# An eight-core decoder layer: slots with ScalarE's score copy first and the gating one slot later, tables behind three units, output projections further apart

### Which function is being tuned?

```python
hp = layer_norm(ALPHA * hp + 0.5 * swiglu(hp, ffn1_w_up, ffn1_w_down), ln1_g, ln1_b)
mp, kp, vp, sp = prompt_mixers(hp, ...)       # sliding-window attention and retention, one projection w_in
merged = sigmoid(ga) * (o_attn @ w_attn_out) + sigmoid(gb) * (r @ w_ret_out)
mp = merged @ w_o                             # r = head_group_norm(o_ret) * silu(gr)
hp = layer_norm(ALPHA * hp + mp, ln2_g, ln2_b)
hp = layer_norm(ALPHA * hp + 0.5 * swiglu(hp, ffn2_w_up, ffn2_w_down), ln3_g, ln3_b)
```

### What does the change do?

1. Start: three up units stand ahead of the two table matmuls on PE and ACT; PE waits for ACT's copies of the tables right behind the matmuls.
2. The projection of the sampled rows moves from slot 2 to the prologue, ahead of the fourth ct chunk, with banks 7 and 0; the transpose of the last tile follows after that chunk.
3. Slots: ACT begins with the copy E, then oa(s-2), on(s-2), qkT(s-1), ct; rT(s-2) stands after four of the eight exps. So `on`, `oa` and POOL's r are one slot later than before. PE goes scores, qkT(s-1), ct, proj_qk, rT(s-2), U(s-1), rs(s-1), PT(s-1), proj_vr, ro(s-1), proj_v, PV(s-1). On DVE rot stands ahead of scm and S. The buffer qk is doubled. In the state slots the first state stands ahead of proj_qk and the other three right behind it.
4. mT has a third buffer, for group 4, at an address that the sampled scores used; POOL waits there for p_sPV.
5. POOL's gate loop: wo is loaded after gate 6, kwT and vwn after gate 8, the third DMA into vwn and its wait stand after gate 14.
6. Output projections: WO_AT loses one entry, and from group 1 on two or three gates lie between any two; behind the gates three up units (NINT = 16) lie between them; ACT's cast hb comes after 512 columns of gates or two units instead of after one.

The core of the diff:

```diff
-NINT = 8
+NINT = 16
-WO_AT = [10, 12, 13, 15, 17, 19, 21, 23, 26, 29, 31, 34, 37, 39]
+WO_AT = [11, 13, 15, 17, 19, 21, 23, 26, 29, 31, 34, 37, 39]
-SMP_SLOT = 2
+SMP_SLOT = 0
...
             for s in range(16):
+                if s >= 2:
+                    pool_r(e, s - 2)
+                e.wait_ge(sem("d_rot"), s + 1)
+                e.tensor_tensor(out=qk[s % 2][:, :, 0:64], in0=rA[:, :, 0, :], in1=rB[:, :, 1, :], op=ALU.add)
...
-                    if i == 3:
-                        pool_gn(e, 15)
-                        e.dma_start(out=kwT[:], in_=ckT).then_inc(sem("ld_kw"), 16)
-                        e.dma_start(out=vwn[:], in_=cvr).then_inc(sem("ld_vw"), 16)
-                        e.wait_ge(sem("st_vn"), 16)
-                        e.wait_ge(sem("ld_vw"), 16)
...
+            for u in range(3 * (NT - done) + 4):
                 o.append(("up", u))
+                if u % 3 == 2 and done < NT:
+                    o.append(("hT", done - 1))
+                    o.append(("wo", done))
+                    done += 1
...
             for s in range(16):
+                b0 = (s - ST_SLOT) * 4
                 pe_scores(e, s)
                 if s >= 1:
                     pe_qkT(e, s - 1)
-                    pe_U(e, s - 1)
                 for _ in CT_SLOT[s]:
                     pe_ct(e, nct)
                     nct += 1
-                if s >= 1:
-                    pe_rs(e, s - 1)
+                if b0 >= 0:
+                    pe_state(e, s, b0)
+                pe_proj_qk(e, s)
+                if b0 >= 0:
+                    pe_state(e, s, b0 + 1)
+                    pe_state(e, s, b0 + 2)
+                    pe_state(e, s, b0 + 3)
                 if s >= 2:
                     pe_rT(e, s - 2, 4)
...
             for s in range(16):
                 act_E(e, s)
+                if s >= 2:
+                    act_oa(e, s - 2)
+                    act_on(e, s - 2)
...
             for s in range(16):
                 dve_E(e, s, own)
+                dve_rot(e, s)
                 if s >= 1:
                     dve_scm(e, s - 1)
                     dve_S(e, s - 1)
-                dve_rot(e, s)
...
                     if late is not None:
-                        act_hb(e, 1, late)
-                        late = None
+                        wait -= GROUPS[GORD[i][0]][1]
+                        if wait <= 0:
+                            act_hb(e, 1, late)
+                            late = None
```

More of the change, by code:

```diff
@@ L322, in build_nc @@
         E = [Z.alloc("E", [128, 8, 128], F32) for _ in range(2)]
-        qk = Z.alloc("qk", [128, 8, 128], BF16)
+        qk = [Z.alloc("qk", [128, 8, 128], BF16) for _ in range(2)]
         qkT = Z.alloc("qkT", [128, 8, 128], BF16)
@@ L664, in pool_m @@
             e.wait_ge(sem("d_mb"), v + 1)
-            if g >= 2 and dt == 0:
+            if g in (2, 3) and dt == 0:
                 e.wait_ge(sem("p_wo"), TILES_OF[g - 2][-1] + 1)
-            e.tensor_tensor(out=mT[g % 2][:, dt, 0:n], in0=ma[v % 2][:, 0:n], in1=tb[v % 2][:, 0:n], op=ALU.add).then_inc(sem("g_m"), 1)
+            if g == 4 and dt == 0:
+                e.wait_ge(sem("p_sPV"), 1)
+            e.tensor_tensor(out=mT[g][:, dt, 0:n], in0=ma[v % 2][:, 0:n], in1=tb[v % 2][:, 0:n], op=ALU.add).then_inc(sem("g_m"), 1)
         def pool_gates(e):
@@ L865, in pe_qkT @@
             for i in range(8):
-                ins = e.transpose(out=psT16[5][:, i * 128:(i + 1) * 128], in_=qk[:, i, :], identity=identb[:])
+                ins = e.transpose(out=psT16[5][:, i * 128:(i + 1) * 128], in_=qk[k % 2][:, i, :], identity=identb[:])
             ins.then_inc(sem("p_qkT"), 1)
@@ L1074, in pe_prog @@
         def pe_prog(e):
+            for u in range(3):
+                pe_unit(e, 0, u)
             e.wait_ge(sem("ld_set"), 16 * 7)
@@ L1259, in act_prog @@
         def act_prog(e):
+            for u in range(3):
+                act_unit(e, 0, u)
             e.wait_ge(sem("set_p"), 1)
@@ L1264, in act_prog @@
             e.copy(out=biasx[:], in_=ps[:, 7, 0:128]).then_inc(sem("set_done"), 1)
-            for u in range(NU):
+            for u in range(3, NU):
                 act_unit(e, 0, u)
@@ L1275, in act_prog @@
             nct = 0
-            for n in range(4):
+            for n in range(5):
                 if n == 3:
                     act_hb(e, 0, NT - 1)
+                    e.wait_ge(sem("p_smp"), 1)
+                    e.copy(out=smp[:].rearrange("p a b -> p (a b)"), in_=ps[:, 7, :]).then_inc(sem("a_smp"), 1)
+                    e.wait_ge(sem("p_kvs"), 1)
+                    e.copy(out=kvs[:], in_=ps[0:NS, 0, 0:256]).then_inc(sem("a_kvs"), 1)
+                if n == 4:
+                    act_hT(e, 0, NT - 1, 6 + (NT - 1) % 2)
                 act_ct(e, nct)
                 nct += 1
-            act_hT(e, 0, NT - 1, 6 + (NT - 1) % 2)
-            act_ct(e, nct)
-            nct += 1
             for s in range(16):
                 act_E(e, s)
+                if s >= 2:
+                    act_oa(e, s - 2)
+                    act_on(e, s - 2)
                 if s >= 1:
@@ L1349, in act_prog @@
                 elif what == "wo":
-                    late = i
+                    late, wait = i, 512
                 elif what == "hT":
@@ L1358, in act_prog @@
                     if late is not None:
-                        act_hb(e, 1, late)
-                        late = None
+                        wait -= 256
+                        if wait <= 0:
+                            act_hb(e, 1, late)
+                            late = None
             for u in range(NINT, NU):
```

112 lines of the change are left out of this document (49 added, 63 removed).

### Where does the old version spend its time?

The page is one execution under the profiler, slowest core; times in us unless marked ns, Lnnn a source line. Parts: engine busy times, 40 slices in busy tenths (PEclk is TensorE's granted clock), DMA queues, the critical chain, the costliest instruction groups (busy, mean ns, idle before and its releaser), DMA issues.

```text
span 1645.3 us, 23200 instructions; the slowest of 8 cores (1628.4 to 1645.3 us)
## 1 busy us (share of the span) xinstructions
PE 1483.0 (90%) x8351; PEld 782.1 (48%) x8351; DVE 677.6 (41%) x1165; ACT 400.7 (24%) x925; POOL 283.8 (17%) x308
## 2 busy tenths in 40 slices
PE   4999999999999777877887989887899999999996
PEld 2555555544444333444443434554365555554442
DVE  0222222245555566665542455544422222225554
ACT  1111111111224555554342222222211111110000
POOL 2000001011111232222232222221010111101111
PEclk9999999999999788887788999998999999999998
DMA  9393335022494000000129211223154555332331
GB/s 154 58 148 58 58 58 84 28 79 90 125 188 115 7 6 6 6 16 29 50 58 194 60 65 65 77 65 104 51 98 90 113 109 112 91 111 92 112 110 61
DMA packets 45808, 131.68 MB, mean 80 GB/s; under 512 B 5496, under 2 KB 9344, under 8 KB 44896
## 3 DMA queue, kind: packets, MB, share of 16 engines
q0 software_dynamic: 16448, 54.05, 21.0%
q1 hardware_dynamic: 29248, 76.14, 14.2%
HBM read 154.20 MB, written 32.09 MB: 113 GB/s over the span
## 4 chain that ended last, share of the span: by engine, by line
PE 78%; DVE 9%; ACT 4%; issue 4%; DMA 3%; POOL 0%; DVEq 0%; SPq 0%; ACTq 0%; POOLq 0%
PE ps L750 37%; PE ps L780 20%; PE ps L928 4%; PE ps L1041 4%; PE ps L819 2%; PE ps L1010 2%; PE ps L1005 2%; DVE xm L1414 2%; DVE xm L1411 1%; ACT on L1226 1%; PE ps L1021 1%; PE ps L762 1%; DMA Jm<-cset 1%; DMA vwn<-cvr 1%; PE ps L1026 1%
## 5 line engine op out<-in xcount | busy, mean ns | idle before, releaser
L750 PE MATMUL ps<-hT,wup 128*128 128x512 bf16 (+2 forms) x3520 | 617.2, 338 | 0.0
L750 PEld LDWEIGHTS ps<-hT,wup 128*128 128x128 bf16 x3520 | 344.6, 98 | 271.8 <-issue 3.3
L780 PE MATMUL ps<-wdn,actT 128*128 128x512 bf16 (+1 forms) x1496 | 325.9, 379 | 2.5 <-DVE actT L1385 2.5
L1385 DVE TENSOR_TENSOR actT<-sg,ps 128x512 bf16<-128x512 f32 (+2 forms) x220 | 128.5, 584 | 465.1 <-ACT sg L1166 465.1
L1166 ACT ACTIVATE sg<-ps 128x512 f32<-128x512 f32 (+2 forms) x220 | 113.3, 515 | 497.9 <-PE ps L750 494.4
L780 PEld LDWEIGHTS ps<-wdn,actT 128*128 128x128 bf16 (+1 forms) x1496 | 144.7, 97 | 176.6 <-issue 3.9
L570 POOL TENSOR_TENSOR mvt<-mvt,cst 128x1 f32<-128x1 f32 x51 | 58.9, 1155 | 502.1 <-DVE mvt L1403 502.1
L1396 DVE SCALAR_TENSOR_TENSOR xr<-ps,xr 128x1024 f32<-128x1024 f32 (+1 forms) x34 | 41.6, 1224 | 136.3 <-PE ps L780 136.3
L1010 PE MATMUL ps<-hT,gw 128*128 128x512 bf16 (+2 forms) x320 | 67.6, 359 | 11.6 <-ACT tb L1257 11.6
L1005 PE MATMUL ps<-hT,gw 128*128 128x512 bf16 (+2 forms) x320 | 65.0, 349 | 13.9 <-ACT ta L1253 13.5
L928 PE MATMUL ps<-w1b,hT 128*128 128x512 bf16 x256 | 74.7, 457 | 0.0
(11 more groups left out here) (180 smaller groups left out, 1338.6 us busy)
## 6 DMA issues: line engine op xcount, KB each, us to landing
wup<-f1u POOLq DMA_DIRECT2D x22, 512.0 KB, 7.2
wup<-f2u POOLq DMA_DIRECT2D x22, 512.0 KB, 6.6
xr<-xp SPq DMA_DIRECT2D x16, 512.0 KB, 4.0
res<-xr SPq DMA_DIRECT2D x16, 512.0 KB, 3.0
xm<-res SPq DMA_DIRECT2D x16, 512.0 KB, 3.2
res<-xm SPq DMA_DIRECT2D x16, 512.0 KB, 2.6
xr<-res SPq DMA_DIRECT2D x16, 512.0 KB, 3.6
yp<-xr SPq DMA_DIRECT2D x16, 512.0 KB, 2.6
```

The lines of the kernel that those rows point to most:

```text
L750: ins = e.matmul(ps[:, b + half, 0:n], lhsT=wup[(j + 2) % 6][:, kc, half, :], rhs=hT[g][:, kc, :], start=(kc == 0), stop=(kc == 7))
L780: ins = e.matmul(ps[0:n, 2 * (i % 3) + dh, :], lhsT=actT[g][:, j, lc:lc + n], rhs=wdn[:, j, dh * 512:(dh + 1) * 512], start=(j == 0), stop ...
L1385: e.tensor_tensor(out=actT[g][:, j, :], in0=sg[u % 3][:, 0:n], in1=ps[:, 2 * pair_of(f, u) + 1, 0:n], op=ALU.mult).then_inc(sem("d_act"), 1)
```

### What were the times without the change?

| | us |
|---|---|
| median of 3 runs | 1643.91 (1643.04 to 1645.19) |
| the profiled execution, its own time | 1647.02 |
| its span (core 3, the slowest) | 1645.3 |
| spans of the 8 cores | 1628.4 to 1645.3, granted clock 0.947 to 0.958 |
| PE busy in the span | 1483.0 (90%) |
| DVE, ACT, POOL busy | 677.6, 400.7, 283.8 |

### What did the forecast say?

PE was taken to bound the feed-forward networks, a ring of waits through ACT, DVE and PE the slots. From 1647.0, -4.3 +4.6 -72 +5 -43 gave 1537, less 3.1 for the profiled execution 1534 us, range 1503 to 1583.

### What happened to the run time?

The kernel now needs 6.9% less time.

| | before | changed |
|---|---|---|
| median, us | 1644.6 (first three runs 1643.9) | 1531.8 |
| time as a ratio | 1 | 0.9313 (95% interval 0.9295 to 0.9332) |
| span of the profiled execution | 1645.3, core 3 | 1529.5, core 7 |
| granted clocks of the cores | 0.947 to 0.958 | 0.981 to 0.989 |

Predicted were 1534 us, between 1503 and 1583. One correction to the description of the kernel: group 3 has 256 columns, not 512; no number rested on it.

A forecast was written before the change was run, and what follows sets the result against it.

The forecast's parts named there:

- Start: Kernel start: units begin 6.3 us earlier, tables come behind the third; -4.3 us, between -3 and -5.
- POOL's r: Slots: r moves beside DVE's bias add and slows it, 0 to 10 us over 14 slots; +5 us taken.
- Sampled projection: Prologue: work moved from slot 2, 5.1 us, fills about 0.5 us of PE waiting; +4.6 us there.
- Plain slots: Slots without more than one ct chunk: DVE's 12.50 us plus idle 1.63, so 14.1 to 14.4 us each.
- slot 1's measure: Slot 1 before the change, 13.60 us with DVE busy 11.97 and idle 1.63, taken as what DVE allows.
- Slots with two chunks: Slots 4 and 8 to 11: second chunk waits for `on` in bank 7, proj_qk some 2 us late; 17 us each.
- State slots: Last four slots: PE waits about 2.1 us for the fourth state's load; 19.5 us each, 78 in all.
- Gates: Gates and output projections: fewer waits for vwn, hb and ta, less lost clock; -43 us, between -30 and -50.
- (a): Slots: waits exchanged, `oa` and `on` delaying qkT and ct copies; gates only -30; 1566 us, 1556 to 1592; chance 0.27.
- (b): Slots: bank-7 chunks and states find waits covered, 14.5 to 16 us each; gates lose 15; 1507, 1495 to 1518; chance 0.17.
- (c): Slots: short regular gaps keep PE at the lower clock for good; slower, 1718 us; chance 0.03.
- (d): Slots: DVE's E still waits on ACT, slot near 20 us; only start, slot 2, gates gain; over 1592; chance 0.03.

The follow-up runs named there:

- the other bank: Changed kernel with two sampled states ahead of proj_qk and two behind, second ct chunk in bank 6, a third behind proj_qk: 1505.2 and 1505.6 us.
- the last version: Kernel with states two and two and second chunk in bank 6 (1505.4), plus VectorE's mask ahead of Pb in slots 12 to 15 alone: 1495.6, 1497.5, 1498.5 us.

### Why was the prediction right, and where its steps were wrong?

The forecast of 1534 lies within 3 us of the runs (1531.0 to 1532.4), in part by luck. The sum itself was 1537 for the profiled execution, and that took 1531.3, 6 us less. The 3.1 us were taken off because the profiled execution of before lay above its median; that of the changed kernel does not. The terms missed on both sides: predicted were -4.3, +4.6, -72, +5 and -43, a sum of -110; measured are -4.2, +2.2, -63 (the slots with POOL's r in them) and -51 (all that stands behind the slots), a sum of -116. One end of the range was worked out wrongly: all slots at slot 1's 13.6 us would give not 15 but 43 us less than 261.

**Start**: right. The first unit runs 6.5 us earlier, the tables come behind the third, and the down stage ends at 500.96 in place of about 505.2.

**Sampled projection**: mis-sized, +2.2 in place of +4.6. The prologue takes 13.34 us with PE busy 12.35 at clock 1.00; before it took 11.10 with 9.72. So the moved work is 2.6 us of PE: I had priced it at 5.1 from slot 2, whose clock was 0.72.

**Plain slots**: the number was right (14.1 to 14.4; 13.9 to 14.7), the reason was not. I said that VectorE, its busy time plus slot 1's idleness, sets them. Leaving out 1.22 us of VectorE's work changed nothing; what sets them is the ring through the mask and proj_qk. That slot 1's measure gave the right number is luck: in slot 1 of before proj_qk stood behind rs, which waited 0.95 us for ACT's copy of qaT, and not behind the mask. The step that failed is "DVE then has nothing to wait for but proj_qk", with proj_qk standing "right behind ct": proj_qk waits for the mask, 16.4 us in ten slots, which I had not seen.

**Slots with two chunks**: right in size (16.6 to 18.1 against 17) and in the cause, the wait for `on`, which the other bank showed.

**State slots**: the term that was too small, 78 predicted and 88.3 measured. The wait for the fourth load was as forecast (2.2 against 2.1), but the wait for the mask (2.1 in slot 13) was larger than the 1.4 us of other idleness in the sum, and the clock was mis-sized: I gave it 1 us a slot. In slot 13 it cost 5.6 (PE busy 19.86 less 19.86 x 0.72 at full clock), and proj_qk took 6.39 us, 3.61 in slot 7:

```profile
722.39 6.39 PE L934 MATMUL ps<-w1b,hT 128*128 128x512 bf16 x16 [2.12 <-DVE E L1445]
728.62 1.84 PE L997 MATMUL ps<-qkT,stR 128*128 128x1 f32 x16
732.63 1.84 PE L997 MATMUL ps<-qkT,stR 128*128 128x1 f32 x8 [2.17 <-DMA stR<-st]
```

Moving one state took out the 8.8 us of the wait for stR, 3.5 of the waits for the mask, and 16 us in all. In slot 13 of core 7, 7.1 us shorter, PE busy fell from 19.86 to 15.92 us for the same work, so more than half of that gain was clock.

**POOL's r**: +5 was too much; VectorE's add lost 1.0 us in one slot and nothing in the others. Groups of POOL and VectorE by line in the slots of the changed kernel (two fences), then POOL's of the one without the add (columns as in the earlier trace rows):

```profile
L665 POOL TENSOR_TENSOR rr<-on,sgr 128x512 bf16<-128x512 f32 x14 | 24.7, 1764 | 35.1 <-ACT on L1237 35.1
```

```profile
L1447 DVE TENSOR_TENSOR E<-E,Bcomb 128x1024 f32<-128x1024 f32 x16 | 20.6, 1289 | 1.7
```

```profile
L665 POOL TENSOR_TENSOR rr<-on,sgr 128x512 bf16<-128x512 f32 x14 | 17.8, 1270 | 34.9 <-ACT on L1237 34.9
```

The add starts first (619.38, r at 619.95) and takes 1.22 us; r takes 1.76 on the mean, and 1.27 where the add is left out. In slot 3 r starts first (559.24, the add at 559.33), and there the add takes 2.25 us and r 1.27. So the one that came second paid. The Trainium skill says in "SBUF — State Buffer", section "Who interferes with whom", that issue order decides who blocks, and this agrees.

**Gates**: mis-sized on the good side, -51 against -43, just outside the ends of -30 and -50. The two causes that I named cost 13 and 34 when undone singly, 47 together; that leaves about 4 us which no run here settles. The two-gate intervals were to cost 3.3 us each for ta; no wait for ta was left. The waits for hb came to 8.0, about as said.

**Rivals**: (a), exchanged waits, holds in part: the mask and `on` took the place of `oa`, 29.6 us against 32.9. But they are not the waits for copies of qkT and ct that (a) named, and the slots are shorter all the same. (b), all waits covered, came only with the further edits: 1505.2 and 1505.6 with bank 6. (c) did not come: the clock in the slots is 0.92, 1.00 in the plain ones, 0.90 and 0.91 in slots 4, 10 and 11, and lower only with the states (0.72 in slot 13). (d) did not come, but with ScalarE's order undone the kernel is 62 us slower, by the place of `on` and `oa` alone.

### What carries over to other kernels?

A stage of which one engine's busy time explains the length is not yet bound by that engine: take the same time off it at two places, and only the place on the ring answers. A wait can be worth more than its length where TensorE's clock is low around it: 12.3 us of waits less made the kernel 16 us faster. And work moved out of a slow stretch costs less than it did there. A bank or buffer that frees early beats an order that asks for a late one: bank 6 in place of bank 7, with the third chunk later, gave 10 us, a later place for all these chunks 3.

### What did the runs show of the hardware?

Matmuls of one column count as busy, and PE's busy share does not tell its clock. Slot 13 of the changed kernel on core 7 has PE busy 19.86 of 24.28 us at a clock of 0.72, with four states of such matmuls and two waits of 2.1 and 2.2 us. The clock is 0.50, the lower level, from 722 to 728 us, behind the first wait, 0.99 from 728 to 730, in which two states run, and 0.50 again from 732 to 738, in and behind the second. With two states moved ahead of proj_qk and the second wait gone the slot has 0.90. The waits are not all of it: in the last version slots 12, 13 and 14 of core 7 have the same states and waits of about 0.4 us ahead of proj_qk, and slots 12 and 14 keep 1.00 (14.7 us) while slot 13 has 0.90 (16.4 us). Waits and one-column matmuls were not separated.

VectorE's add and POOL's r, which overlap and both read two operands in SBUF, did not share the loss: the one that started second lost a little less than the overlap. In slot 7 the add, first by 0.57 us, took 1.22, and r went from 1.27 alone to 1.79; in slot 3, with r first by 0.09 us, r took 1.27 and the add went from 1.22 to 2.25.
